# Feed-forward loops with the high and low activations side by side as one 512-column moving operand

**Profiler page.** The page is one execution under the profiler, slowest core; times in us unless marked ns, Lnnn a source line. Parts: engine busy times, 40 slices in busy tenths (PEclk is TensorE's granted clock), DMA queues, the critical chain, the costliest instruction groups (busy, mean ns, idle before and its releaser), DMA issues.

```text
span 860.9 us, 13971 instructions
## 1 busy us (share of the span) xinstructions
PE 850.1 (99%) x5674; PEld 764.5 (89%) x5674; DVE 540.1 (63%) x582; ACT 433.2 (50%) x584; POOL 47.5 (6%) x117
## 2 busy tenths in 40 slices
PE   8999999999999999999999999999999999999996
PEld 8877999999998898989999999999767999999995
DVE  5897644444548688886855555467576575555553
ACT  6676533444344786646544444346565454444431
POOL 3100000000001101200000000022000000000000
PEclk9999999999999999999999999999999999999999
DMA  9734366555554674445866555435403485555501
GB/s 337 282 140 148 123 198 194 193 176 187 173 196 150 209 235 144 137 158 145 269 213 195 192 181 180 140 125 176 149 22 122 150 263 183 190 188 179 182 36 49
DMA packets 92182, 148.71 MB, mean 173 GB/s; under 512 B 4496, under 2 KB 71584, under 8 KB 91760
## 3 DMA queue, kind: packets, MB, share of 16 engines
q1 hardware_dynamic: 90608, 143.90, 50.4%
q0 software_dynamic: 1248, 4.02, 1.5%
q10 hardware_dynamic: 288, 0.27, 0.1%
HBM read 147.10 MB, written 1.05 MB: 172 GB/s over the span
## 4 chain that ended last, share of the span: by engine, by line
PE 94%; DVE 2%; DMA 2%; SPq 1%; ACT 1%; issue 0%; DVEq 0%; POOLq 0%; POOL 0%; ACTq 0%
PE bank L1914 29%; PE bank L1916 28%; PE bank L1915 28%; DMA w_raw<-laid_swa_w_in_blocks 2%; PE bank L1986 1%; PE bank L2559 1%; PE bank L2582 1%; PE bank L2544 1%; PE bank L2538 1%; PE bank L2309 1%; PE bank L2092 1%; PE bank L2111 1%; PE bank L2281 0%; PE bank L2128 0%; DVE arena L1359 0%
## 5 line engine op out<-in xcount | busy, mean ns | idle before, releaser
L1190 DVE TENSOR_TENSOR w_lo<-w_raw,w_hi 128x2048 fp32r<-128x2048 f32 (+2 forms) x126 | 282.6, 2251 | 148.5 <-ACT w_hi L680 148.3
L1914 PE MATMUL bank<-xT_hi,w_hi 128*128 128x256 f32 x1068 | 304.2, 285 | 0.1
L1916 PE MATMUL bank<-xT_hi,w_lo 128*128 128x256 f32 x1068 | 302.3, 283 | 0.0
L1915 PE MATMUL bank<-xT_lo,w_hi 128*128 128x256 f32 x1068 | 302.2, 283 | 0.0
L680 ACT ACTIVATE w_hi<-w_raw 128x2048 fp32r<-128x2048 f32 (+1 forms) x128 | 239.4, 1877 | 89.5 <-PE bank L1916 82.4
L1914 PEld LDWEIGHTS bank<-xT_hi,w_hi 128*128 128x128 f32 x1068 | 203.9, 191 | 4.9 <-issue 2.0
L1915 PEld LDWEIGHTS bank<-xT_lo,w_hi 128*128 128x128 f32 x1068 | 204.0, 191 | 2.0 <-issue 0.2
L1916 PEld LDWEIGHTS bank<-xT_hi,w_lo 128*128 128x128 f32 x1068 | 204.0, 191 | 0.2
L1914 PE MATMUL bank<-w_hi,ff_hi 128*128 128x512 f32 x344 | 134.7, 391 | 0.0
L1915 PE MATMUL bank<-w_lo,ff_hi 128*128 128x512 f32 x344 | 134.4, 391 | 0.0
L1916 PE MATMUL bank<-w_hi,ff_lo 128*128 128x512 f32 x344 | 133.9, 389 | 0.0
(11 more groups left out here) (261 smaller groups left out, 733.5 us busy)
## 6 DMA issues: line engine op xcount, KB each, us to landing
w_raw<-in_ffn_w SPq DMA_DIRECT2D x64, 1024.0 KB, 5.3
w_raw<-in_ffn_w_gate_up SPq DMA_DIRECT2D x22, 1024.0 KB, 5.0
w_raw<-in_ab_w_in SPq DMA_DIRECT2D x12, 1024.0 KB, 6.8
w_raw<-in_ffn_w_down SPq DMA_DIRECT2D x11, 1024.0 KB, 4.9
w_raw<-in_swa_w_out SPq DMA_DIRECT2D x4, 1024.0 KB, 7.1
w_raw<-in_ab_w_out SPq DMA_DIRECT2D x4, 1024.0 KB, 4.9
w_raw<-in_c_w_out SPq DMA_DIRECT2D x4, 1024.0 KB, 5.0
w_raw<-laid_swa_w_in_blocks SPq DMA_DIRECT2D x3, 1024.0 KB, 13.7
```

The lines of the kernel that those rows point to most:

```text
L1190: dve.tensor_tensor(view(w_lo, ch), view(w_raw, ch), view(w_hi, ch).bitcast(F32), ALU.subtract).then_inc(S["lo_done"], 1)
L1914: pe.matmul(out, sh, mh, start=first, stop=False)
L1915: pe.matmul(out, sh, ml, start=False, stop=False)
L1916: return pe.matmul(out, sl, mh, start=False, stop=last)
```

**Old kernel.**

| quantity | value |
|---|---|
| time, median of 3 runs (lowest, highest) | 863.18 us (862.85, 863.5) |
| the profiled execution's own time; its span | 863.04 us; 860.9 us |
| TensorE matmul busy | 850.1 us, 99% of the span, 5674 matmuls |
| VectorE busy | 540.1 us, 63% |
| ScalarE busy | 433.2 us, 50% |
| granted TensorE clock | 0.999 of full |
| chain that ended last | TensorE 94%, VectorE 2%, DMA 2% |

**Reference program.**

```python
SEQ, D_MODEL, D_FF, D_FF_2 = 256, 1024, 2816, 4096

def swiglu_ffn(h, w_gate_up, w_down):               # once, "ffn1"
    gu = h @ w_gate_up
    return (jax.nn.silu(gu[..., :D_FF]) * gu[..., D_FF:]) @ w_down
...
for layer in range(DEPTH_2):                        # two layers, "ffn2a" and "ffn2b"
    ...
    hf = rms_norm_2(x, ffn_norm[layer])
    x = x + jnp.square(jax.nn.relu(hf @ ffn_w1[layer])) @ ffn_w2[layer]
```

**Patch.** In the steady loops, TensorE multiplies the high weights by a moving operand that holds the high activations in its first 256 columns and the low ones in the other 256; the low weights go over the first 256 only. A bank of PSUM then holds one block of 128 features as two parts, and VectorE adds them into a new buffer in SBUF, which the nonlinearity or the product reads. The activation buffers are laid out anew for this, so that the writers of them write in four pieces. The first and last chunks of each phase go on with three narrow matmuls; their up product in the first feed-forward moves from bank 1 to bank 2.

```diff
-        xT_hi = sb("xT_hi", [P, NT, KT, P], F32R)
-        xT_lo = sb("xT_lo", [P, NT, KT, P], F32R)
+        xT = sb("xT", [P, KT, 2, NT, P], F32R)
+        xT_hi = xT[:, :, 0].rearrange("p k t c -> p t k c")
+        xT_lo = xT[:, :, 1].rearrange("p k t c -> p t k c")
...
+        ff_g = take(P, 2, SEQ)
...
+        def main_and_cross(b):
+            return psum[:, b:b + 2].rearrange("p f (s c) -> p f c s", s=2)
...
+            def feature_stacked(ch, b):
+                hi, lo = view(w_hi, ch), view(w_lo, ch)
+                for f in range(2):
+                    for k in range(KT):
+                        pe.matmul(bank[b + f], hi[:, k, f * P:(f + 1) * P], xT[:, k].rearrange("p s t c -> p (s t c)"),
+                                  start=k == 0, stop=False)
+                        last = pe.matmul(bank[b + f][:, 0:SEQ], lo[:, k, f * P:(f + 1) * P],
+                                         xT[:, k, 0].rearrange("p t c -> p (t c)"), start=False, stop=k == KT - 1)
+                last.then_inc(S["mm_done"], 1)
```

TensorE, first feed-forward, and then the other two:

```diff
             with pe.Fori(0, N1 - 3) as it:
-                gate(c[5], 2, it)
+                arrived(c[5], it, 3)
+                pe.wait_ge(S["ff1_sg"], 2 + it)
+                feature_stacked(c[5], 0)
                 down(c[6], 1, it)
                 arrived(c[7], it, 3)
-                feature_major(c[7], bank[1])
+                feature_stacked(c[7], 2)
...
-                up2(c[3], 0)
+                pe.wait_ge(S["ff2_relu"], N2 * f + 2)
+                up2_stacked(c[3], 0)
                 down2(f, c[4], 1, 1)
-                up2(c[5], 1)
-                with pe.Fori(0, N2 // 2 - 2) as it:
+                up2_stacked(c[5], 1)
+                with pe.Fori(0, N2 // 2 - 3) as it:
                     down2(f, c[6], 2, 0, it)
-                    up2(c[7], 0, it)
+                    up2_stacked(c[7], 0, it)
                     down2(f, c[8], 3, 1, it)
-                    up2(c[9], 1, it)
+                    up2_stacked(c[9], 1, it)
+                down2(f, c[-6], N2 - 4, 0)
+                up2(c[-5], 0)
+                down2(f, c[-4], N2 - 3, 1)
+                up2(c[-3], 1)
```

VectorE:

```diff
+            def gate_sum(ch, i, it=0):
+                dve.wait_ge(S["mm_done"], ch.index + 1 + 3 * it)
+                dve.tensor_reduce(ff_g[:], main_and_cross(0), axis=AX, op=ALU.add).then_inc(S["ff1_gs"], 1)
+
+            def hidden_of_sum(ch, i, it=0):
+                dve.wait_ge(S["ff1_sg"], i + 1 + it)
+                dve.wait_ge(S["mm_done"], ch.index + 1 + 3 * it)
+                dve.tensor_reduce(ff_g[:], main_and_cross(2), axis=AX, op=ALU.add).then_inc(S["ff1_us"], 1)
+                dve.wait_ge(S["ff1_us"], i - 1 + it)
+                dve.tensor_tensor(ff_h[:], ff_act[:], ff_g[:], ALU.mult).then_inc(S["ff1_h"], 1)
+                dve.wait_ge(S["ff1_hi"], i + 1 + it)
+                dve.tensor_tensor(ff_lo[0][:], ff_h[:], ff_hi[0][:].bitcast(F32), ALU.subtract).then_inc(S["ff1_lo"], 1)
...
             with dve.Fori(0, N1 - 4) as it:
+                gate_sum(c[5], 2, it)
                 low(c[8], it, 3)
                 low(c[9], it, 3)
-                hidden(c[7], 2, it)
+                hidden_of_sum(c[7], 2, it)
                 low(c[10], it, 3)
...
+            def up_sum(f, ch, i, it=0):
+                dve.wait_ge(S["mm_done"], ch.index + 1 + 4 * it)
+                dve.tensor_reduce(ff_g[:], main_and_cross(2 * (i % 2)), axis=AX, op=ALU.add).then_inc(S["ff2_sum"], 1)
...
                 with dve.Fori(0, N2 // 2 - 2) as it:
+                    up_sum(f, c[3], 2, it)
                     low(c[6], it, 4)
                     hidden2(f, 2, 0, it)
                     low(c[7], it, 4)
+                    up_sum(f, c[5], 3, it)
                     low(c[8], it, 4)
```

More of the change, by code:

```diff
@@ L317, in build @@
             "head1_loaded head2_loaded swa_rb_ready swa_R_psum swap_ready "
-            "ff1_sg ff1_h ff1_t ff1_hi ff1_lo ff2_t ff2_relu ff2_h ff2_hi ff2_lo "
+            "ff1_gs ff1_us ff2_sum ff1_sg ff1_h ff1_t ff1_hi ff1_lo ff2_t ff2_relu ff2_h ff2_hi ff2_lo "
             "swa_q_ready swa_k_ready swa_v_ready swa_scores swa_biased swa_nmax swa_probs swa_pt_psum "
@@ L370, in xn_turn, with by_k @@
             return 2 * xn_order.index((n, t)) + 1 + j - 2 * NT
+        def by_k(b):
+            return b.rearrange("p (k c) -> p k c", c=P)
+        def main_and_cross(b):
+            return psum[:, b:b + 2].rearrange("p f (s c) -> p f c s", s=2)
         def latent_psum(i):
@@ L718, in transposed_high @@
                     act.wait_ge(S["t_psum"], 4 * (n - 1) + 2 * t + half + 1)
-                    act.activation(xT_hi[:, t, 4 * half:4 * half + 4, :].rearrange("p k c -> p (k c)"),
-                                   bank[2 * t + half][:], ACT.Copy).then_inc(S["xTh_ready"], 1)
+                    act.activation(xT_hi[:, t, 4 * half:4 * half + 4, :],
+                                   by_k(bank[2 * t + half]), ACT.Copy).then_inc(S["xTh_ready"], 1)
             def enter(use, n, then):
@@ L831, in silu_gate, with silu_of_sum @@
                                ACT.Silu).then_inc(S["ff1_sg"], 1)
+            def silu_of_sum(i, it=0):
+                act.wait_ge(S["ff1_gs"], i - 1 + it)
+                act.activation(ff_act[:], ff_g[:], ACT.Silu).then_inc(S["ff1_sg"], 1)
             def hidden_high(i, it=0, buf=0):
@@ L852, in _ @@
             with act.Fori(0, N1 - 4) as it:
-                silu_gate(c[5], 2, it)
+                silu_of_sum(2, it)
                 high(c[8], it, 3)
@@ L857, in _ @@
                 high(c[10], it, 3)
-            silu_gate(c[-7], N1 - 2)
+            silu_of_sum(N1 - 2)
             high(c[-4])
@@ L1010, in relu_square, with relu_square_of_sum @@
                 act.activation(ff_hi[buf][:], ff_act[:], ACT.Square).then_inc(S["ff2_hi"], 1)
+            def relu_square_of_sum(f, i, buf, it=0):
+                act.wait_ge(S["ff2_sum"], (N2 - 4) * f + i - 1 + 2 * it)
+                act.wait_ge(S["ff2_lo"], N2 * f + i + 2 * it)
+                act.activation(ff_act[:], ff_g[:], ACT.Relu).then_inc(S["ff2_relu"], 1)
+                act.wait_ge(S["ff2_relu"], N2 * f + i + 1 + 2 * it)
+                act.activation(ff_hi[buf][:], ff_act[:], ACT.Square).then_inc(S["ff2_hi"], 1)
             def squared_relu(f, after):
@@ L1028, in squared_relu @@
                     high(c[6], it, 4)
-                    relu_square(f, c[3], 2, 0, it)
+                    relu_square_of_sum(f, 2, 0, it)
                     high(c[7], it, 4)
                     high(c[8], it, 4)
-                    relu_square(f, c[5], 3, 1, it)
+                    relu_square_of_sum(f, 3, 1, it)
                     high(c[9], it, 4)
@@ L1216, in transposed_low @@
                     k = slice(4 * half, 4 * half + 4)
-                    dve.tensor_tensor(xT_lo[:, t, k, :].rearrange("p k c -> p (k c)"), bank[2 * t + half][:],
-                                      xT_hi[:, t, k, :].rearrange("p k c -> p (k c)").bitcast(F32),
+                    dve.tensor_tensor(xT_lo[:, t, k, :], by_k(bank[2 * t + half]), xT_hi[:, t, k, :].bitcast(F32),
                                       ALU.subtract).then_inc(S["xTl_ready"], 1)
@@ L1449, in hidden @@
                 dve.wait_ge(S["mm_done"], ch.index + 1 + 3 * it)
-                dve.tensor_tensor(ff_h[:], ff_act[:], bank[1][:].rearrange("p (a b) -> p a b", a=2),
+                dve.tensor_tensor(ff_h[:], ff_act[:], bank[2][:].rearrange("p (a b) -> p a b", a=2),
                                   ALU.mult).then_inc(S["ff1_h"], 1)
@@ L1471, in _ @@
             with dve.Fori(0, N1 - 4) as it:
+                gate_sum(c[5], 2, it)
                 low(c[8], it, 3)
                 low(c[9], it, 3)
-                hidden(c[7], 2, it)
+                hidden_of_sum(c[7], 2, it)
                 low(c[10], it, 3)
+            gate_sum(c[-7], N1 - 2)
             low(c[-4])
@@ L1478, in _ @@
             step(dve.tensor_tensor(both_gains, gain[:, 0], gain[:, 1], ALU.mult))
-            hidden(c[-5], N1 - 2)
+            hidden_of_sum(c[-5], N1 - 2)
             for ch in c[-3:]:
@@ L2206, in _ @@
             arrived(c[4])
-            feature_major(c[4], bank[1])
+            feature_major(c[4], bank[2])
             with pe.Fori(0, N1 - 3) as it:
-                gate(c[5], 2, it)
+                arrived(c[5], it, 3)
+                pe.wait_ge(S["ff1_sg"], 2 + it)
+                feature_stacked(c[5], 0)
                 down(c[6], 1, it)
                 arrived(c[7], it, 3)
-                feature_major(c[7], bank[1])
+                feature_stacked(c[7], 2)
             gate(c[-4], N1 - 1)
@@ L2215, in _ @@
             pe.wait_ge(S["ff1_h"], N1 - 1)
-            feature_major(c[-3], bank[1])
+            feature_major(c[-3], bank[2])
             down(c[-2], N1 - 2, ts=(0,))
@@ L2378, in up2, with up2_stacked @@
                 feature_major(ch, bank[buf])
+            def up2_stacked(ch, buf, it=0):
+                arrived(ch, it, 4)
```

(1 more changed line is left out.)

**Forecast.** The prediction took TensorE to bound the kernel through its matmul start spacing. 640 groups at 12.7 ns less each give 8.1 us, hence 855.3 us, range 852.8 to 859.0.

**Effect.** Run time stayed within half a per cent, down by 0.3%.

The changed kernel takes 861.19 us (median of 8 runs, 859.8 to 861.71), the one before 863.43 us beside it (862.85 to 864.55). The ratio is 0.997, 95% interval 0.996 to 0.998. It is faster, by 2.2 us (0.3%) where 8.1 were forecast, and 861.19 lies above the forecast range (852.8 to 859.0).

What follows compares the result with a forecast made beforehand.

Steps and rivals of the forecast that it cites:

- TensorE bounds the loops, and a chunk costs the spacing of its matmul starts: Feed-forward loops: TensorE carries 94% of the chain that ended last, matmuls start back to back, so start spacing sets chunk time.
- A group, one wide and one narrow matmul, costs 226.9 + 119.8 = 346.7 ns, 12.7 less than three narrow matmuls: Stacked chunks: one 512-column and one 256-column matmul replace three of 256 (359.4 ns), saving 12.7 ns per group.
- the worst pace of wide matmuls: Stacked chunks: if wide matmuls start 230 ns apart, like the down chunk's first seven, the gain is 6.1 us.
- 40 chunks, 640 groups: Three feed-forwards: 8 x 2 stacked chunks in the first, 2 x (2 + 5 x 2) in the others, 16 groups each: 8.1 us.
- The sum takes 1.23 us and 2 us of slack stay at the tightest place: First feed-forward, hidden values before down matmuls: of 3.5 us slack, sum and handover take 1.3, shorter gate chunk 0.2.
- Nothing waits in the squared-relu loops: Squared-relu loops: a whole down chunk lies between, so the added sums make nothing wait.
- the narrow chunks at the edges of the phases keep their pace: First and last chunks of each phase: the narrow matmuls there keep their pace.
- Slower, if the strided sum ran at a quarter of the pace: First loop: a 4.9 us sum makes TensorE wait some 2 us or more in 8 rounds, about 870 us; slower: chance 0.05.

**Why the prediction was right in its direction and wrong in its size.**

The main cause of the small gain: putting wide (512 columns) and narrow (256 columns) matmuls in turn slows TensorE itself. With nothing changed but their order within a chunk, 16 wide and then 16 narrow, a chunk of the squared-relu loops went from 5.64 to 5.54 us, and the three feed-forward stretches (each from the start of the first down matmul of a feed-forward to that of its last; 506.99 us before the change) together from 504.06 to 499.87 us (the whole kernel took 855.73 us beside 862.72 for the one before). That is 4.2 of the 5.2 us by which the change fell short of its 8.1 us there: it brought 2.9. The second cause is a wait of 1.2 us at the end of the first feed-forward. Without both the gain is 8.3 us, slightly more than forecast.

- **TensorE bounds the loops, and a chunk costs the spacing of its matmul starts: right.** TensorE went from 850.1 to 848.0 us busy with 640 matmuls fewer, and 42 us more work on VectorE cost the loops nothing.
- **A group, one wide and one narrow matmul, costs 226.9 + 119.8 = 346.7 ns, 12.7 less than three narrow matmuls: this is the step that failed.** Both figures were read in stretches of one width and added for a stretch where the widths alternate. Alternating, the pair measured 352.6 ns (235.9 for the wide one, 116.8 for the narrow one), so a group saved 7 ns and not 12.7. In unmixed runs of 16 the same matmuls took 226.9 and 119.4 ns, the forecast figures; with only wide ones, a wide one took 226.6. A wide matmul over the stacked activations is thus not slow in itself, and neither is the turn of high and low weights. The prediction had seen that the first wide matmuls after a narrow chunk start 230 ns apart, but took it for the worst pace of wide matmuls, worth 6.1 us instead of 8.1, and not as a sign that a neighbour of another width costs time.
- **40 chunks, 640 groups: right.** With the order mended and the wait below removed, the stretches took 498.69 us instead of the 506.99 before the change, 8.3 less, where 8.1 were forecast.
- **The sum takes 1.23 us and 2 us of slack stay at the tightest place: the duration was right, the place was not the tightest.** The sums took 1.22 to 1.23 us and the low half of the hidden values came 2.1 us ahead of the down matmuls. But the prediction followed the hidden values only to their own reader. At the end of the first feed-forward, ScalarE's work on the last up weights is queued behind them, and TensorE waits for those weights: 1.19 us. Before the change that chain already ended just at the moment of its use (VectorE's low half at 258.35 us, the matmul at 258.41, 0.2 us after the one before it), so it had no slack to pay the sum with. What the loop had gained in eight rounds was given back there: the stretch took 170.34 us after 170.55. With the high part of those weights moved ahead of the hidden values it took 169.14 us, and the kernel 859.07 us beside 862.72.
- **Nothing waits in the squared-relu loops, and the narrow chunks at the edges of the phases keep their pace: right.** Each of the 24 stacked chunks of these loops took 5.64 us, and a chunk of 48 narrow matmuls 5.75 us before and after. The loops lose time only to the turn of the widths.
- **Slower, if the strided sum ran at a quarter of the pace: it did not**; a stride of 256 elements in PSUM left the sum at 1.23 us.
- The last part, some 0.7 us between the 2.9 us gained in the stretches and the 2.2 us between the medians, no step of the prediction had. In the profiled run of the changed kernel the granted clock was 0.91 in two windows of 20 us outside the stretches, and one of them cost 1.4 us. The kernel before had runs with as low a mean clock, and at the same mean clock the kernels are about 3 us apart (859.8 us against 862.4 to 863.2 at 0.999). For the eight runs of the kernel before that gave 863.43 us no clock is on record, so that these 0.7 us are the clock's is likely but not shown.

What makes alternating widths slow inside TensorE stays open. The Trainium skill, "TensorE: Matmul & The Clock Gate", section "Back-to-back issue gap", says that in a stream of weight loads and matmuls both together set the spacing; every matmul here has its own weight load, so no run here tests that. The same section of the Trainium skill gives for the lone matmul N/2.4 GHz + 2.5 ns, by which 256 and 512 columns would be an estimated 109 and 216 ns, and for a stream with weight loads about 131 ns at 512 columns. The traces are about 11 ns above the first at either width, 119.8 and 226.9 ns, and far above the second; the measurement decides. The same page of the Trainium skill, section "LDWEIGHTS (loading the stationary operand)", prices a load by its columns over 1.2 GHz, an estimated 107 ns for 128. The profiles give most loads 187 to 192 ns, and between narrow matmuls one load overlaps the next. By the page's figure a narrow matmul would be only just long enough to cover a load; no run here shows that this is the reason.

**What to carry to other kernels.**

A start-to-start time read in a uniform stretch of matmuls holds for a uniform stretch: when a change mixes widths, put equal widths next to each other (here two at a time gave back 3.9 of the 4.2 us, sixteen all of it), and take the price of a mixed order from a mixed stretch. When an instruction is added to an engine off the critical path, follow not only the reader of its result but everything queued behind it, on the next engine too, up to the last rounds of a loop and its way out, where the order is often another than in the steady state. Compare kernels that differ by tenths of a per cent by stretches of the trace, since one dip of the clock elsewhere cost 1.4 us here, half of what the change brought.

**What the runs showed of the hardware.**

- Matmuls of 512 and 256 columns in turn, each with its own weight load: 352.6 ns a pair; two and two: 347.7 ns (5.564 us a chunk over 16); 16 and 16: 346.2 ns (5.54 us over 16). A chunk of 512-column matmuls behind them took 5.47, 5.45 and 5.47 us (squared-relu loops). The loss is not in proportion to the number of switches.
- Start to start among their like, 256 columns take 119.4 to 119.8 ns and 512 columns 226.6 to 226.9 ns, so some 13 ns of each matmul seem not to depend on its width. At 512 columns it is the same whether weights or activations move.
- A VectorE sum of two elements that lie 256 apart in PSUM, 1024 elements in and 512 out per partition, took 1.22 to 1.23 us, the same as a reduction of 1024 contiguous elements to 4.
